# Expert output rows gathered four tokens by 32 picks, a pair of heads late, in a fused encoder block

## The edit

The output rows are gathered in another layout and later. The 32 picks of a pair of heads form a group (8 groups p). The ids of a group are turned by 32x32 blocks (`eidT`), so that gather r brings, on its 128 partitions, 32 picks of each of four tokens (r, r+32, r+64, r+96) in place of one pick of 128 tokens. The gathers of v of group p-1 are started beside those of u of group p, step by step, so in the first group there is only u and behind the last only v. The gelu is done for 16 picks at once, the weights are multiplied, turned (`wT`) and written once per group into a zero-filled tile `zd` of 32 columns per gather, four of them non-zero. TensorE multiplies each gather by this 32-column tile four times, once for each 512 columns of v, and the four results go to four groups of 32 PSUM partitions of one bank (r % 4). The residual and the final norm follow this new order of rows: squares, a small matmul that adds the four parts, and a final scaling by 512 columns; tile 0's norm moves into group 5. The choice of the picks of both tiles' heads is moved into tile 0 (`CHOSEN`), four heads per group, five operations per step in the first group and four later. The number and size of gathers is what it was. The core of the diff (declarations, constants and semaphores left out):

```diff
-        gfin_b = sbt(exp_, "gfin_b", [P, D])
+        gfin_q = sbt(exp_, "gfin_q", [P, 512])
+        eid = sbt(exp_, "eid", [P, PAIRS, 2 * TOPK], U32)
+        eidT = sbt(exp_, "eidT", [P, PAIRS, 2 * TOPK], U32)
+        gw = sbt(exp_, "gw", [P, PAIRS, 2 * TOPK])
+        sums = sbt(exp_, "sums", [P, 4, 32])
+        av = sbt(exp_, "av", [P, 2, 2 * TOPK])
+        ga = sbt(exp_, "ga", [P, 2, 2 * TOPK])
+        wp = sbt(exp_, "wp", [P, 2, 2 * TOPK])
+        wT = sbt(exp_, "wT", [P, 2, 32])
+        fin = sbt(exp_, "fin", [P, TT, 16])
...
+        CHOSEN = [(0, 0)] + [c for g in range(PH // 2) for c in ((0, 2 * g + 1), (1, 2 * g), (1, 2 * g + 1), (0, 2 * g + 2)) if c[1] < PH]
+        def chosen(T, h):
+            return CHOSEN.index((T, h))
+        def chosen_in(g):
+            return range(1 + 4 * g, min(5 + 4 * g, len(CHOSEN)))
+        def pair_of(T, h):
+            return T * (PH // 2) + h // 2
...
+            rows_out = out.rearrange("(t c j) (n i) -> t n c j i", t=TT, j=4, n=4)
             for t in range(TT):
-                for c in range(2):
-                    sp.wait_ge(s_fin, 2 * t + c + 1)
-                    cols = slice(c * D // 2, (c + 1) * D // 2)
-                    sp.dma_start(out[t * P:(t + 1) * P, cols], xn[:, t, cols]).then_inc(s_out, 16)
-            sp.wait_ge(s_out, 2 * 16 * TT)
+                for half in range(2):
+                    sp.wait_ge(s_fin, 4 * t + 2 * half + 2)
+                    for n in range(4):
+                        at = slice(1024 * half, 1024 * (half + 1))
+                        sp.dma_start(rows_out[t, n, :, 2 * half:2 * half + 2, :],
+                                     xn[32 * n:32 * n + 32, t, at].rearrange("p (j i) -> p j i", j=2)).then_inc(s_out, 16)
...
             pool.wait_ge(s_wdone, RING + W_PQ)
-            for T in range(TT):
-                for g in range(PH // 2):
-                    for hh in range(2):
-                        hd = T * PH + 2 * g + hh
-                        pool.wait_ge(s_eid, hd + 1)
-                        for j in range(TOPK):
-                            m = hd * TOPK + j
-                            s = j % UV
-                            at = bass.IndirectOffsetOnAxis(ap=eid[:, hh, j:j + 1], axis=0)
-                            if T == 0 and hh == 0 and j == 1:
-                                pool.wait_ge(s_rows, TT)
-                            if T == 0 and hh == 0 and j == 2:
-                                pool.wait_ge(s_wdone, RING + W_PQ + 2)
-                            pool.wait_ge(s_dot, m + 1)
-                            pool.indirect_dma_start(uv[:, s, 0, :], None, u_tab, at).then_inc(s_u[s], 16)
-                            pool.wait_ge(s_ex, m + 1)
-                            pool.indirect_dma_start(uv[:, s, 1, :], None, v_tab, at).then_inc(s_vv[s], 16)
+            def input_rows_of(p, i):
+                T, h, j = p // 4, 2 * (p % 4) + i // TOPK, i % TOPK
+                m = PICKS * p + i
+                if j == 0:
+                    pool.wait_ge(s_eid, chosen(T, h) + 1)
+                if p == 0 and i == 1:
+                    pool.wait_ge(s_rows, TT)
+                if p == 0 and i == 2:
+                    pool.wait_ge(s_wdone, RING + W_PQ + 2)
+                pool.wait_ge(s_dot, m + 1)
+                pool.indirect_dma_start(uv[:, m % UV, 0, :], None, u_tab,
+                                        bass.IndirectOffsetOnAxis(ap=eid[:, p, i:i + 1], axis=0)).then_inc(s_u[m % UV], 16)
+            def output_rows_of(p, r):
+                m = PICKS * p + r
+                if r == 0:
+                    pool.wait_ge(s_eT, p + 1)
+                pool.wait_ge(s_ex, m + 1)
+                pool.indirect_dma_start(uv[:, m % UV, 1, :], None, v_tab,
+                                        bass.IndirectOffsetOnAxis(ap=eidT[:, p, r:r + 1], axis=0)).then_inc(s_vv[m % UV], 16)
+            for p in range(PAIRS + 1):
+                for i in range(PICKS):
+                    if p < PAIRS:
+                        input_rows_of(p, i)
+                    if p:
+                        output_rows_of(p - 1, i)
+                    if p == 0 and i == 8:
+                        pool.wait_ge(s_wdone, RING + W_PQ + 3)
+                        pool.memset(zd[:, :, :], 0.0).then_inc(s_zero, 1)
...
-            def experts(T, g, first=False, last=False):
-                for i in range(2 * TOPK):
-                    hh, j = i // TOPK, i % TOPK
-                    hd = T * PH + hh + 2 * g
-                    act.wait_ge(s_dot, hd * TOPK + j + 1 + UV)
-                    nc.scalar.activation(ga[:, hh, j:j + 1], av[:, hh, j:j + 1], ACT.Gelu_apprx_tanh, scale=st[:, 2 + T:3 + T]).then_inc(s_gl, 1)
-                    if first and i == 0:
-                        peer_query(2, 0)
-                    if first and i == 2:
-                        peer_query(3, 0)
-                        peer_scores(1, 0)
-                    if j == (PICKS_FROM + 5 if first and hh == 0 else 7) and not (last and T == TT - 1 and hh == 1):
-                        gate_exp(hd + 1, 1 - hh)
-                    if T == 0 and not last:
-                        at = i - LATE if first else i
-                        if at in (5, 9, 13, 17):
-                            peer_query((at - 5) // 4, g + 1)
-                        if at in (12, 20):
-                            peer_scores((at - 12) // 8, g + 1)
-            for T in range(TT):
+            def gelus(p, hh):
+                act.wait_ge(s_dot, UV + PICKS * p + TOPK * (hh + 1))
+                if p >= 2:
+                    act.wait_ge(s_wp, p - 1)
+                at = slice(TOPK * hh, TOPK * (hh + 1))
+                nc.scalar.activation(ga[:, p % 2, at], av[:, p % 2, at], ACT.Gelu_apprx_tanh, scale=st[:, 2 + p // 4:3 + p // 4]
+                                     ).then_inc(s_gl, 1)
+            def squares_of(T):
                 if T == 0:
-                    experts(0, 0, first=True)
-                for g in range(1 - T, PH // 2 - 1):
-                    experts(T, g)
-                experts(T, PH // 2 - 1, last=True)
-                act.wait_ge(s_frt, 3 * T + 1)
-                nc.scalar.activation(st[:, 14:15], st[:, 9:10], ACT.Sqrt).then_inc(s_fsq, 1)
-                for n in range(4):
-                    if n < 3:
-                        act.wait_ge(s_acc, 3 * T + n + 1)
-                    else:
-                        act.wait_ge(s_ex, UV + (T + 1) * PH * TOPK)
-                    nc.scalar.activation(hs2[:, T, n * 512:(n + 1) * 512], ps[:, 4 * T + n, :], ACT.Square,
-                                         accum_out=st[:, 4 + n:5 + n]).then_inc(s_fsq, 1)
-                act.wait_ge(s_frt, 3 * T + 3)
-                nc.scalar.activation(st[:, 12:13], st[:, 11:12], ACT.Sqrt).then_inc(s_fsq, 1)
+                    act.wait_ge(s_ex, UV + PICKS * 4)
+                    for j in range(4):
+                        nc.scalar.activation(hs2[:, 0, 512 * j:512 * (j + 1)], ps[:, j, :], ACT.Copy).then_inc(s_fcp, 1)
+                else:
+                    nc.scalar.activation(st[:, 14:15], st[:, 9:10], ACT.Sqrt)
+                spare = hs2 if T else xn
+                for j in range(4):
+                    if T:
+                        act.wait_ge(s_ex, UV + PICKS * PAIRS - 3 + j)
+                    nc.scalar.activation(spare[:, T, 512 * j:512 * (j + 1)], ps[:, 4 * T + j, :], ACT.Square,
+                                         accum_out=fin[:, T, j:j + 1]).then_inc(s_fsq, 1)
+            def roots_of(T):
+                act.wait_ge(s_frt, T + 1)
+                nc.scalar.activation(fin[:, T, 8:12], fin[:, T, 4:8], ACT.Sqrt).then_inc(s_fsq, 1)
+            peer_query(2, 0)
+            peer_query(3, 0)
+            peer_scores(1, 0)
+            for p in range(PAIRS):
+                exps = list(chosen_in(p)) if p < PH // 2 else []
+                for i in range(PICKS):
+                    if p and i == 1:
+                        gelus(p - 1, 1)
+                    if i % 8 == 5 and i // 8 < len(exps):
+                        gate_exp(exps[i // 8])
+                    if i == TOPK + 1:
+                        gelus(p, 0)
+                    if p < PH // 2 - 1:
+                        if i in (5, 9, 13, 17):
+                            peer_query((i - 5) // 4, p + 1)
+                        if i in (12, 20):
+                            peer_scores((i - 12) // 8, p + 1)
+                    if p == PAIRS // 2 + 1 and i == 3:
+                        squares_of(0)
+                    if p == PAIRS // 2 + 1 and i == 8:
+                        roots_of(0)
+            gelus(PAIRS - 1, 1)
+            squares_of(1)
+            roots_of(1)
...
-            def select(hd, hh, src=None):
+            def select(n, src=None):
+                T, h = CHOSEN[n]
+                hd = T * PH + h
                 k = [0]
 
                 def tl(ins):
                     k[0] += 1
                     ins.then_inc(s_tk, 1)
```

(223 more changed lines are left out.)

## The program it belongs to

```python
def peer_ffn(h, w_q, sub_k1, sub_k2, u_emb, v_emb):
    ...
    v1, i1 = lax.top_k(s1, PEER_TOPK)
    v2, i2 = lax.top_k(s2, PEER_TOPK)
    cand = (v1[..., :, None] + v2[..., None, :]).reshape(T, PEER_HEADS, PEER_TOPK * PEER_TOPK)
    sc, ci = lax.top_k(cand, PEER_TOPK)
    ...
    eidx = e1 * PEER_KEYS + e2
    gate = jax.nn.softmax(sc, axis=-1)
    ...
        u = jnp.take(u_emb, ec, axis=0)
        a = jnp.einsum('cd,chkd->chk', hc, u, preferred_element_type=f32)
        w = (gc * jax.nn.gelu(a)).astype(hc.dtype)
        vv = jnp.take(v_emb, ec, axis=0)
        return jnp.einsum('chk,chkd->cd', w, vv).astype(hc.dtype)
...
    hs = hs + peer_ffn(rms_norm(hs, norm_ffn[l]), ...)
    hs = rms_norm(hs, norm_final)
```

## Where the time went without the edit

| | before |
|---|---|
| time, median of 3 | 2032.27 us (2031.9 to 2032.66) |
| profiled execution: span | 2028.8 us |
| PE (TensorE) busy | 1738.1 us (86%) |
| DVE (VectorE) busy | 1295.6 us (64%) |
| ACT (ScalarE) busy | 497.4 us (25%) |
| POOL (GpSimd) busy | 721.7 us (36%) |
| moved by DMA | 687.77 MB, mean 339 GB/s |
| of these by GpSimd's queue (gathers and some weights) | 589.34 MB |

### Profiler output for the unedited kernel

How to read it: one execution, slowest core, us unless ns; L and a number is a source line. 1 busy time by engine, 2 the same in 40 slices (tenths; PEclk the granted TensorE clock), 3 DMA queues, 4 the chain that set the end, 5 groups by cost and what they waited for, 6 DMA issues and landing times. The chain is left out here.

```text
span 2028.8 us, 21817 instructions
## 1 busy us (share of the span) xinstructions
PE 1738.1 (86%) x7792; PEld 1086.8 (54%) x7792; DVE 1295.6 (64%) x2448; ACT 497.4 (25%) x1060; POOL 721.7 (36%) x711
## 2 busy tenths in 40 slices
PE   7999899999999999889879977777777777777776
PEld 5988788888998865445326523223222222222222
DVE  4635888885554565665666666667666676676654
ACT  6633555656343311101101111012010110110101
POOL 2023233331450145434335533433334334443342
PEclk9999999999999999999999999999999999999999
DMA  4587698887556699999999999999999999999996
GB/s 186 165 178 182 159 206 209 205 200 239 177 184 242 245 413 421 422 421 422 421 422 421 422 421 422 421 421 407 422 421 421 422 421 422 420 421 421 422 421 273
DMA packets 115899, 687.77 MB, mean 339 GB/s; under 512 B 12880, under 2 KB 12880, under 8 KB 41168
## 3 DMA queue, kind: packets, MB, share of 16 engines
q0 software_dynamic: 96768, 589.34, 76.1%
q1 hardware_dynamic: 19040, 97.24, 13.6%
HBM read 684.44 MB, written 2.10 MB: 338 GB/s over the span
## 5 line engine op out<-in xcount | busy, mean ns | idle before, releaser
L1853 PE MATMUL ps<-uv,dg 128*128 128x512 f32 x2048 | 949.8, 609 | 257.1 <-DVE dg L1376 252.2
L1366 DVE CUSTOM_DVE_ANT_0 uv<-uv,xn 128x2048 f32<-128x2048 f32 x256 | 586.9, 2292 | 393.1 <-DMA uv<-u_tab,eid 392.7
L1853 PEld LDWEIGHTS ps<-uv,dg 128*128 128x128 f32 x2048 | 377.1, 192 | 805.6 <-DVE dg L1376 416.6
L506 POOL DMA_INDIRECT uv<-v_tab,eid x256 | 269.0, 1051 | 671.0 <-PE ps L1853 648.3
L822 ACT ACTIVATE ga<-av,st 128x1 f32<-128x1 f32 x256 | 75.4, 294 | 1148.2 <-DVE av L1366 1148.2
L504 POOL DMA_INDIRECT uv<-u_tab,eid x256 | 275.5, 1076 | 181.6 <-DVE eid L1348 97.5
L884 DVE TENSOR_TENSOR low_ring<-ring,wh 128x2048 fp32r<-128x2048 f32 x43 | 101.2, 2354 | 74.4 <-ACT wh L526 74.2
L1376 DVE TENSOR_SCALAR dg<-prm,ga,gw 128x128 f32<-128x128 f32 x256 | 104.9, 410 | 54.1 <-ACT ga L822 44.8
L473 POOL DMA_DIRECT2D parts<-W x80 | 70.3, 879 | 159.2 <-ACT parts L644 129.4
L1525 PE MATMUL ps<-hH,parts 128*128 128x256 f32 x400 | 123.7, 309 | 2.0 <-DMA parts<-W 2.0
L1520 PE MATMUL ps<-xn,ring 128*128 128x256 f32 x480 | 112.9, 385 | 0.5 <-ACT gates L672 0.5
(11 more groups left out here) (292 smaller groups left out, 2253.2 us busy)
## 6 DMA issues: line engine op xcount, KB each, us to landing
ring<-W SPq DMA_DIRECT2D x61, 1024.0 KB, 5.2
parts<-W POOLq DMA_DIRECT2D x160, 320.0 KB, 5.7
ring<-W SPq DMA_DIRECT2D x40, 384.0 KB, 5.4
xn<-x SPq DMA_DIRECT2D x4, 1024.0 KB, 8.2
uv<-u_tab,eid POOLq DMA_INDIRECT x256
uv<-v_tab,eid POOLq DMA_INDIRECT x256, 15.1
bwt<-bw SPq DMA_DIRECT2D x8, 256.0 KB, 6.4
cwt<-cw SPq DMA_DIRECT2D x8, 256.0 KB, 6.8
```

Of the source, the lines that this page charges most:

```text
L506: pool.indirect_dma_start(uv[:, s, 1, :], None, v_tab, at).then_inc(s_vv[s], 16)
L1366: nc.vector.tensor_tensor_reduce(uv[:, j % UV, 0, :], uv[:, j % UV, 0, :], xn[:, T, :], 1.0, 0.0, ALU.mult, ALU.add, av[:, hh, j:j + 1]).t ...
L1853: ins = nc.tensor.matmul(ps[:, 4 * T + n, :], dg[:, j % 2, :], uv[:, j % UV, 1, n * 512:(n + 1) * 512], start=False, stop=last and i == 2 ...
```

## Expected

Transfers were taken to bound the kernel, all gathers kept: 2032 + 20 (first group) + 5 (last group) - 5 (end and tile change) = 2052 us, with a share for slower products 2055 us, range 2042 to 2082.

## Timing with the edit

The edit cost 1.5% of the run time.

The changed kernel takes 2063.04 us (median of 4 runs, 2061.19 to 2065.01) against 2032.22 us before, a ratio of 1.0151 with a 95% interval from 1.0137 to 1.0166. That is 31 us slower, and 8 us above the predicted 2055 us, within its range.

A forecast was written before the change was run, and what follows sets the result against it.

The forecast's parts named there:

- What bounds the stage: From first to last gather: transfers bound the kernel, DMA share 1.01 at 421 GB/s; work taken off the engines is off the path.
- The first group, said to cost 20 us: Only u gathered, at VectorE's pace: about 29 dots and four heads take 109 us, transfers fill about 90; some 20 idle.
- The last group, said to cost 5 us: 32 gathers of v alone, 80 us: about 5 us latency if column groups overlap, 30 us if they do not.
- the end, said to save 3: Behind the last landing: the dot, gelu and diagonal go, saving about 3 us.
- The change of tiles, said to save 2 us: Where the tiles change, transfers ran at 415 GB/s before; 2 us saved there.
- The other side: New spread of rows lands each v gather 5% sooner, 32 us over 256, about 2023 us; chance of faster 0.03.
- the 3 us added for slower products: Share for TensorE's products being slower, taking the forecast from the sum of 2052 to 2055 us.

## Afterwards

### Why the prediction came out on the right side, and 8 us low

**The main cause.** The change starts the output rows a group of 32 steps late, so its first group moves input rows only, and there the pace is VectorE's and not the transfers'. In the 160 us of this stage 325 GB/s were moved where 416 were before: 34.6 us of transfers are missing, and the kernel is 31 us slower. VectorE was busy 139 of these 160 us, and from 738 to 825 us every gather of input rows waited 2.5 to 3.8 us for a dot to free its slot. The stage was shown to be the cause by taking work from it. With no heads chosen in it the kernel took 2039.4 us, 24 less; with two heads chosen in it in place of four, the second from step 16 of the group on, when its scores are there, 2048.9 us, 14 less. With the same two heads chosen one right after the other the kernel took 2060.2 us, since of the 14 us won in the first group 11 were lost again in the next two, where VectorE stood 19.5 and 17.9 us before scores that had not come.

**What bounds the stage.** Right. It was read from 421 GB/s while TensorE and VectorE were busy 299 and 264 of 400 us. TensorE's work fell by 457 us in all, and between 1500 and 1900 us the transfers ran at 422 GB/s after and 421 before. The work taken off the engines bought nothing there.

**The first group, said to cost 20 us: it cost 34.6.** The mechanism was right, and this is the term that was mis-sized. 29 dots and four heads were put at 109 us from the first dot on, and set against 90 us of transfers. Two things were wrong in it. First, the transfers begin with the first gather at 702.90, and the first dot is at 713.54: these 10.6 us were left out on one side. Second, the first v was issued 118 us behind the first dot and not 109; 4.6 of these 9 us are a wait of VectorE for the scores of head 1. From 700 to 830 us the transfers ran at 313 GB/s, so 97 of these 130 us were filled and 33 were not. 3 us more were missing up to 850, and 2 us were missing in this stretch before the change too, which leaves 34. The two prices inside the 109 us were off in opposite ways. A dot was taken as 2.38 us with its read, but the rows of before show 2.30 (712.25 to 714.55), and dots that followed each other came every 2.21 us; a head was taken as 10 us, but four took 47 (100 us from 730.44 to 830.48, less 24 dots).

Told by cause, the same 34.6 us are 22 for the four heads and 12 for the input rows alone, and these 12 were put at nothing: 29 dots are 69 us by the predicted price and 90 us of transfers were at hand. With no choice in the group it still lost them: 5 before 740 us, where only four gathers can be out before the first dot and not eight, and about 7 later. Those 7 were read as GpSimd's: beside dots that follow each other it issued a gather every 2.7 us.

**The last group, said to cost 5 us, and the end, said to save 3.** The question was whether products in four column groups (the four groups of 32 PSUM partitions) overlap. They do: 1.06 us for what takes 3.43 us in one column group, and the kernel with all four results written to one group of 32 partitions took 2107.3 us, 44 more. The first 38 us of the last group had 403 GB/s, a loss of 1.6 us, and behind that a gather came every 2.49 us. From the last landing to the end it is 12.1 us where it was 14.9, since one product and the norm follow it and no longer dot, gelu and diagonal: the 3 us were right. Group and end together are 4.5 us shorter than before, where 2 us longer were forecast.

**The change of tiles, said to save 2 us.** Right: 2.5.

**Not foreseen.** At the ends of groups 1 and 2 GpSimd waited 12.9 us for the ids of the next group's first head, the last of four to be chosen. It cost 3.2 us of transfers, and went when that choice ended sooner: with two heads chosen per group, the second from step 16 on, the stretch from 990 to 1180 us had 421 GB/s in place of 414.

**The other side** (v gathers that land 5% sooner in the new layout) did not show: 422 GB/s with it, 421 without.

With the measured terms the sum is 2032 + 34.6 + 3.2 - 2.5 - 4.5 = 2062.8 us, against 2063.0 measured. That the forecast missed by only 8 us is partly luck: it was 18 us too low in the first group and the wait for ids, and 10 us too high in the last group, the change of tiles and the 3 us added for slower products, of which nothing showed. What stays open: that the 7 us of the first group come from the dots holding up GpSimd's issues is read from the timeline; no run changed that alone, and four slots of input rows, held until a dot is done, may be too few as well. Neither was it tried to put the output rows a group late without a stage of input rows alone.

### What to carry to other kernels

When transfers bound a loop, delaying one of its two streams makes a first stage with only the other: price it by the slowest engine of that stage, from the first transfer and not from the first computation, and keep all work that can wait out of it. Relief for an engine that already waits for the transfers buys nothing. And work that is moved has to be checked against when its inputs arrive: with a head chosen before its scores were there, VectorE stood 19.5 us, and a gain of 14 us shrank to 3.

### What the runs showed of the hardware

TensorE's granted clock, 0.99 (2.4 GHz) over the kernel before, was 0.51 (close to 1.2 GHz) between 1500 and 1900 us after, where TensorE was busy in short bursts for 154 of 400 us; it stayed at 0.96 in the kernel with one column group, which kept it busy 294 of 400 us. The lower clock cost nothing there: 1.94 us of products are hidden behind 4.98 us per step. The Trainium skill, page "TensorE: Matmul & The Clock Gate", Part 3 on packing small matmuls, says that outputs in distinct 32-partition groups run concurrently and gives 2.38 times for three of them; the trace agrees, with 3.2 times for four.

GpSimd's issue of a gather took 0.95 us beside VectorE's small operations, and 1.9 to 2.9 us when it began inside a dot: in the kernel with two heads chosen per group the gathers begun at 786.32, 788.53 and 791.23 us took 1.91, 2.40 and 2.49 us, and each ended 0.8 us behind its dot. The Trainium skill, "GPSIMD Engine Reference", section Key points, says that GpSimd shares its SBUF interfaces with VectorE and contends with its instructions of two SBUF inputs; the dot is one (u rows and token rows), and these three gathers agree. Not every such instruction showed it: the gather at 775.84 us of the changed kernel kept 0.95 us beside two `TENSOR_TENSOR` of 0.42 us that read two tiles too.
